# A two-layer hybrid encoder on eight cores: first transfers, GpSimd's share and the order of work around the first attention

### What is the reference?

```python
def trunk(x, p, ...):            # float32, D_MODEL 1024, 8 heads of 64, 2 kv heads, D_FF 2816
    h = x
    for i in range(2):
        z = rmsnorm(h, attn_norm_g[i]) @ w_in[i]
        q, k, v, gb, gc, u = split(z)
        q = rope(rmsnorm(q, q_norm_g[i])); k = rope(rmsnorm(k, k_norm_g[i]))
        o_attn = softmax(q @ k.T * HEAD_DIM ** -0.5) @ v
        o_conv = gb * dwconv3(gc * u, mix_conv_w[i])
        mixed = concat([rmsnorm(o_attn, attn_out_g[i]), rmsnorm(o_conv, conv_out_g[i])])
        h = h + mixed @ w_out[i]
        g, up = split(dwconv3(rmsnorm(h, ffn_norm_g[i]) @ w_up[i], ffn_conv_w[i]))
        h = h + (silu(g) * up) @ w_down[i]
        h = h + sigmoid(h @ w_ple_gate[i]) * (p[i] @ w_ple_proj[i])
    return h
```

### What does the change do?

- SyncE issues the first input pair first, then eight columns of gains of their own, the first weights, the other three input pairs, and only then the second and third weights; the rest of the vectors follows later. ScalarE and VectorE take the first splits in that order.
- GpSimd keeps only the additions near the end of a layer. VectorE makes all low parts, all cosine and sine products and the sums of squares of the mixed tiles (the first squares are written straight into the sums by ScalarE).
- The softmax scale goes into the gains of k; the maximum is written negated by the reduction itself. ScalarE normalises the first score tile of each unit, VectorE the second.
- In the first layer v's turned rows get a bank half of their own, and TensorE waits for v's low part at the first weighing and no longer before the first unit. Several operations that stood before the units (`w_low` 9 and 10, the third z split, the second mixer step) move into units 0 to 2. The input sums, their spread and the first head sums are slipped in later.
- The buffer `top` goes and 32 bytes of padding come in its place.

```diff
         flags = sb("flags", [P, N_FLAGS])
-        top, neg_top, total, inv_total = (sb(n, [P, 4]) for n in ("top", "neg_top", "total", "inv_total"))
+        neg_top, total, inv_total = (sb(n, [P, 4]) for n in ("neg_top", "total", "inv_total"))
+        sb("windows_to_64_bytes", [P, 8])
...
             for l in range(DEPTH):
-                w_in_load(l, 0)
                 if l == 0:
-                    sp.dma_start(vc[:], vec).then_inc(vec_set, 16)
+                    gains = slice(V_ATTN, V_ATTN + KT)
                     residual(0)
+                    sp.dma_start(vc[:, 0, gains], vec[:, 0, gains]).then_inc(gains_set, 16)
+                    w_in_load(l, 0)
                     residual(1)
-                    w_in_load(l, 1)
                     residual(2)
                     residual(3)
+                    w_in_load(l, 1)
                     w_in_load(l, 2)
                     sp.dma_start(mat[:], mats).then_inc(const_in, 16)
+                    sp.dma_start(vc[:, 0, KT:N_VEC], vec[:, 0, KT:N_VEC]).then_inc(vec_set, 16)
+                    sp.dma_start(vc[:, 1, :], vec[:, 1, :]).then_inc(vec_set, 16)
                     for to, of in ((flags, flags_of), (cos_sin, tables), (cos_sin_own, tables_own),
...
                 pe.wait_ge(pt_lo_made.sem, pt_lo_made.done(l, q_no(n, TILES - 1)))
+                if n == 0 and l == 0:
+                    pe.wait_ge(v_lo.sem, v_lo.done(l, 0))
                 if n:
...
                     between = {
-                        (1, 7): input_sums,
-                        (2, 1): lambda: factor_spread(l, F_IN, "C", T),
-                        (2, 6): lambda: head_sums(l, 0), (3, 0): lambda: head_sums(l, 1),
+                        (2, 0): input_sums,
+                        (2, 3): lambda: factor_spread(l, F_IN, "C", T),
+                        (2, 7): lambda: head_sums(l, 0), (3, 0): lambda: head_sums(l, 1),
                         (3, 2): lambda: head_spread(l, 0), (3, 4): lambda: head_spread(l, 1),
...
                             scores(l, 0)
-                pe.wait_ge(v_lo.sem, v_lo.done(l, 0))
+                if l:
+                    pe.wait_ge(v_lo.sem, v_lo.done(l, 0))
                 left_over = iter([(*mix_job(q), kt) for q in range(FIRST_MIX[l], N_MIX) for kt in range(KT)])
...
-                    w_high(l)
-                    act.wait_ge(vec_set, 16)
+                    act.wait_ge(gains_set, 16)
                     for t in range(KT):
...
                                              scale=vc[:, l, V_ATTN + t:V_ATTN + t + 1]).then_inc(in_hi_made.sem, 1)
-                        if t == 3 or t == 7:
+                        if t == 1:
                             w_high(l)
-                        if t == 5:
-                            square_in(l, 0)
-                            square_in(l, 1)
-                        if t == 6:
-                            square_in(l, 2)
-                    for t in range(3, KT):
+                        if t % 2 and t < 7:
+                            square_in(l, t // 2)
+                    w_high(l)
+                    square_in(l, 3)
+                    w_high(l)
+                    for t in range(4, KT):
                         square_in(l, t)
+                    act.wait_ge(vec_set, 32)
                     w_high(l)
...
                     nc.scalar.activation(probs[rows, n % 2, t, :], ps["C"][rows, t * T:(t + 1) * T], ACT.Exp,
-                                         bias=neg_top[rows, c:c + 1], scale=SCALE,
+                                         bias=neg_top[rows, c:c + 1],
                                          accum_out=total[rows, c:c + 1]).then_inc(exped.sem, 1)
+                def norm(n):
+                    c = 2 * (n % 2)
+                    act.wait_ge(inverted.sem, inverted.done(l, q_no(n, 0)))
+                    a = probs[0:QT[l], n % 2, 0, :]
+                    nc.scalar.activation(a, a, ACT.Copy, scale=inv_total[0:QT[l], c:c + 1]).then_inc(normed[0].sem, 1)
...
                     exp(0, t)
+                norm(0)
                 if l == 0:
...
                             exp(n + 1, t)
+                        norm(n + 1)
                     if n + 1 == UNITS[l]:
                         nc.scalar.activation(warm[:], eps[:], ACT.Sqrt)
-                    if n == 0 and l == 0:
+                    if n == 1 and l == 0:
                         z_high(l, 4)
...
         def _(pool):
-            for e in (*lo_made.values(), summed, z_cos, h_next[0], in_sum[1]):
+            for e in (h_next[0], in_sum[1]):
                 e.open(pool)
             nc.gpsimd.memset(eps[:], EPS).then_inc(eps_set, 1)
-            ahead = [0]
-            def w_low(l):
-                g = ahead[0]
-                if l or g == JOBS:
-                    return
-                ahead[0] += 1
-                (s, k), n, i = slot_of(g), weight_tiles_of(g) * P, g % PARTS
-                pool.wait_ge(hi_made[s].sem, hi_made[s].done(l, k))
-                nc.gpsimd.tensor_tensor(w_lo[i][:].rearrange("p k n -> p (k n)")[:, 0:n],
-                                        raw[ring_of(l, s, k)][:, 0:n],
-                                        w_hi[i][:].rearrange("p k n -> p (k n)")[:, 0:n].bitcast(F32),
-                                        ALU.subtract).then_inc(lo_made[s].sem, 1)
-            def z_cosine(l, r):
-                n, table = z_cols(l, r), cos_sin_own if l and r else cos_sin
-                pool.wait_ge(z_scaled.sem, z_scaled.done(l, r))
-                pool.wait_ge(z_hi.sem, z_hi.done(l, r - 2))
-                pool.wait_ge(z_lo.sem, z_lo.done(l, r - 2))
-                nc.gpsimd.tensor_tensor(zcos[r % 2][:, 0:n], z[r % 4][:, 0:n], table[:, 0, :],
-                                        ALU.mult).then_inc(z_cos.sem, 1)
...
                 if l == 0:
-                    ahead[0] += 1
-                    w_low(l)
-                    pool.wait_ge(lo_made["A"].sem, lo_made["A"].done(0, 0))
-                    w_low(l)
-                pool.wait_ge(tables_in, 96)
-                if l == 0:
-                    for r in range(5):
-                        z_cosine(l, r)
-                    pool.wait_ge(z_sin.sem, z_sin.done(l, 3))
-                    pool.wait_ge(z_swapped[0].sem, z_swapped[0].done(l, 11))
-                    nc.gpsimd.tensor_tensor(zrot[0], zrot[0], cos_sin[:, 1, :], ALU.mult).then_inc(z_sin.sem, 1)
-                else:
-                    z_cosine(l, 0)
-                    z_cosine(l, 1)
-                pool.wait_ge(f_summed.sem, f_summed.done(l, F_IN))
-                nc.gpsimd.memset(sum_h[:, 0:n_own], 0.0).then_inc(summed.sem, 1)
-                def add_square(k, acc):
-                    pool.wait_ge(squared.sem, squared.done(l, k))
-                    pool.wait_ge(summed.sem, summed.done(l, k + 1))
-                    nc.gpsimd.tensor_tensor(acc[:, 0:n_own], acc[:, 0:n_own], sq[:, 0:n_own],
-                                            ALU.add).then_inc(summed.sem, 1)
-                for n in range(UNITS[l]):
-                    if n == 0:
-                        nc.gpsimd.memset(sum_c[:, 0:n_own], 0.0).then_inc(summed.sem, 1)
-                    j = ATTN_SQ[l].get(n)
-                    if j is not None:
-                        add_square(2 * j, sum_h)
-                    j = CONV_SQ[l].get(n)
-                    if j is not None:
-                        add_square(2 * j + 1, sum_c)
-                add_square(6, sum_h)
-                add_square(7, sum_c)
+                    pool.wait_ge(vec_set, 32)
...
         def _(dve):
-            for e in (*emptied.values(), in_lo_made, f_inverted, f_widened, z_scaled, z_sin, z_roped, z_lo,
-                      v_lo, padded, gated, mid_gated, left, right, mixed, topped, neg_topped, inverted, normed,
+            for e in (*emptied.values(), *lo_made.values(), in_lo_made, f_inverted, f_widened, z_scaled, z_cos, summed,
+                      z_sin, z_roped, z_lo, v_lo, padded, gated, mid_gated, left, right, mixed, neg_topped, inverted,
+                      normed[1],
                       pt_lo_made, o_out, scaled, added, *up_filled, *up_left, *up_right, act_lo_made,
...
+            def add_mixed_square(l, k):
+                acc = (sum_h, sum_c)[k % 2][:, 0:W[l]]
+                dve.wait_ge(squared.sem, squared.done(l, k))
+                if k >= 3:
+                    dve.wait_ge(summed.sem, summed.done(l, k - 3))
+                nc.vector.tensor_tensor(acc, acc, sq[:, 0:W[l]], ALU.add).then_inc(summed.sem, 1)
             def pads(l, bufs):
...
+            def z_cosine(l, r):
+                n, table = z_cols(l, r), cos_sin_own if l and r else cos_sin
+                dve.wait_ge(z_scaled.sem, z_scaled.done(l, r))
+                dve.wait_ge(z_hi.sem, z_hi.done(l, r - 2))
+                dve.wait_ge(z_lo.sem, z_lo.done(l, r - 2))
+                nc.vector.tensor_tensor(zcos[r % 2][:, 0:n], z[r % 4][:, 0:n], table[:, 0, 0:n],
```

(104 more changed lines are left out.)

1 line of the change is left out of this document (added).

### What did one profiled run look like?

One profiled execution on the slowest core, in us unless ns is written; L12 is line 12 of the kernel. 1 busy time (PEld: TensorE's weight loads), 2 busy tenths in 40 slices (PEclk: granted clock), 3 DMA queues, 4 the chain that ended last, 5 costly groups with the idle time before them and its releaser, 6 DMA issues.

```text
span 885.0 us, 12173 instructions; the slowest of 8 cores (881.3 to 885.0 us)
## 1 busy us (share of the span) xinstructions
PE 849.7 (96%) x4676; PEld 722.6 (82%) x4676; DVE 557.2 (63%) x1046; ACT 334.7 (38%) x580; POOL 52.2 (6%) x47
## 2 busy tenths in 40 slices
PE   4997999989999999999999999999999989999998
PEld 2776877778888888888888888887767889999998
DVE  3568899988967777642577776433456865643521
ACT  5334556664444444321344443322223363311210
POOL 1122010020000000000000000000130010000000
PEclk9998999999999999999999999999999998999999
DMA  8243011112322223332132334422039637998962
GB/s 255 81 110 116 25 49 48 49 49 98 118 72 95 96 96 114 131 101 81 53 98 99 103 98 142 150 72 72 25 112 318 221 111 218 289 330 257 316 203 74
DMA packets 31401, 113.75 MB, mean 129 GB/s; under 512 B 4976, under 2 KB 5360, under 8 KB 31088
## 3 DMA queue, kind: packets, MB, share of 16 engines
q1 hardware_dynamic: 31344, 112.98, 40.1%
HBM read 111.22 MB, written 0.44 MB: 126 GB/s over the span
## 4 chain that ended last, share of the span: by engine, by line
PE 79%; DVE 14%; ACT 3%; issue 2%; DMA 1%; SPq 0%; POOL 0%; DVEq 0%; ACTq 0%
PE psA L510 10%; PE psB L510 10%; PE psA L500 9%; PE psA L502 9%; PE psA L501 9%; PE psB L500 9%; PE psB L502 9%; PE psB L501 9%; DVE top L1540 2%; DVE pt_lo L1557 2%; DMA h<-in_x 1%; DVE w_lo L1258 1%; PE psD L806 1%; PE psC L806 1%; PE psC L557 1%
## 5 line engine op out<-in xcount | busy, mean ns | idle before, releaser
L844 ACT CAST w_hi<-raw 128x1024 fp32r<-128x1024 f32 (+1 forms) x94 | 103.1, 1098 | 115.1 <-PE psA L502 66.0
L500 PE MATMUL psA<-in_hi,w_hi 128*128 128x512 f32 x280 | 114.6, 409 | 13.2 <-DVE in_lo L1247 13.2
L1258 DVE TENSOR_TENSOR w_lo<-raw,w_hi 128x1024 fp32r<-128x1024 f32 (+1 forms) x91 | 118.3, 1300 | 4.8 <-ACT w_hi L844 4.4
L500 PE MATMUL psB<-in_hi,w_hi 128*128 128x512 f32 x280 | 112.9, 403 | 0.0
L502 PE MATMUL psA<-in_hi,w_lo 128*128 128x512 f32 x280 | 110.7, 395 | 0.0
L501 PE MATMUL psA<-in_lo,w_hi 128*128 128x512 f32 x280 | 110.5, 394 | 0.0
L502 PE MATMUL psB<-in_hi,w_lo 128*128 128x512 f32 x280 | 109.2, 390 | 0.0
L501 PE MATMUL psB<-in_lo,w_hi 128*128 128x512 f32 x280 | 109.1, 390 | 0.0
L1088 ACT ACTIVATE mix<-mix,vc 128x512 f32<-128x512 f32 (+1 forms) x88 | 48.8, 555 | 138.3 <-DVE mix L1293 81.3
L500 PEld LDWEIGHTS psA<-in_hi,w_hi 128*128 128x128 f32 x280 | 53.7, 192 | 25.0 <-issue 12.8
L502 PEld LDWEIGHTS psA<-in_hi,w_lo 128*128 128x128 f32 x280 | 53.3, 190 | 11.6
(11 more groups left out here) (233 smaller groups left out, 1440.5 us busy)
## 6 DMA issues: line engine op xcount, KB each, us to landing
raw<-in_w_up SPq DMA_DIRECT2D x88, 512.0 KB, 3.7
raw<-in_w_down SPq DMA_DIRECT2D x32, 704.0 KB, 6.0
raw<-in_w_in SPq DMA_DIRECT2D x36, 512.0 KB, 6.2
raw<-in_w_out SPq DMA_DIRECT2D x16, 512.0 KB, 4.1
raw<-in_w_gate SPq DMA_DIRECT2D x16, 512.0 KB, 7.0
h<-in_x SPq DMA_DIRECT2D x4, 512.0 KB, 10.7
mix<-in_w_proj SPq DMA_DIRECT2D x2, 1024.0 KB, 7.9
mix<-mix SPq DMA_DIRECT2D x20, 64.0 KB, 2.0
```

Of the source, the lines that this page charges most:

```text
L500: nc.tensor.matmul(out, hi_w, hi, start=first, stop=False)
L844: nc.scalar.copy(w_hi[g % PARTS][:].rearrange("p k n -> p (k n)")[:, 0:n], raw[ring_of(l, s, k)][:, 0:n]).then_inc(hi_made[s].sem, 1)
L1258: nc.vector.tensor_tensor(w_lo[i][:].rearrange("p k n -> p (k n)")[:, 0:n], raw[ring_of(l, s, k)][:, 0:n], w_hi[i][:].rearrange("p k n -> ...
```

### What were the times without the change?

| | |
|---|---|
| median of 3 runs | 892.3 us (886.35 to 894.17) |
| the profiled execution's own time | 886.77 us |
| its span, slowest core | 885.0 us (cores: 881.3 to 885.0) |
| PE busy | 849.7 us, 96% |
| DVE busy | 557.2 us, 63% |
| ACT busy | 334.7 us, 38% |
| POOL busy | 52.2 us, 6% |
| chain that ended last | PE 79%, DVE 14%, ACT 3%, issue 2%, DMA 1% |
| 85 to 197 us (attention, layer 0) | PE 105.04, DVE 100.87, ACT 69.25, POOL 12.19 of 112 us busy |
| first job of TensorE | 12.14 to 21.3 us |
| a DVE add of 128x512 f32 (`sum_h`) | 0.69 us |
| low part of a weight tile, 128x1024 | GpSimd 2.37 and 2.56 us, DVE 1.22 us |

### What did the forecast say?

TensorE, busy for 849.7 of 885.0 us, was taken to set the end, leaving only its first-layer gaps and the low clock behind them to win. Gains of 3.5 + 5.5 + 3 = 12 us took 892.3 to 880 us, range 874 to 888.

### What happened to the run time?

Faster: a run takes 1.3% less time than it did.

The changed kernel takes 880.66 us (median of 6 runs, 880.22 to 882.44) against 893.15 us of the kernel before (median of 6, 886.35 to 894.17), timed side by side: ratio 0.987, 95% interval 0.9847 to 0.9893, or 12.5 us less. In some executions, of most kernels here, all four cores of a die, once those of both, show a lower mean granted clock than the others, down to 0.81, and the time is 896 to 1001 us; they are left out, and the rest are called comparable.

The account below looks back on a forecast made before the run.

Parts of the forecast that it names:

- The sum of 12 us: Whole kernel: 3.5 us at the start, 5.5 in the first layer's attention and 3 from the waits for pt_lo.
- The start: Kernel start: first matmul near 10.5 us, last input pair some 2 us earlier, first job over near 18; gain 3 to 4 us.
- The order of v: First layer's attention: the 4.6 us wait for v's low part and the low clock's some 3 us shrink; gain 5 to 6 us.
- The waits for pt_lo: First layer's attention units: 6.5 us of TensorE's waits in total, of which a lighter VectorE gains 3 us.
- The way to no gain that was feared: All 16 units: waiting for VectorE's reciprocal and later low weights 9 and 10 cost 0.7 us each; time stays near 891 us.
- The second layer: Second layer's attention: waits little and should not move; the added cosines may cost 0.5 us.
- the two terms for attention: First layer's attention: 5.5 us from the order of v and 3 us from shorter waits for pt_lo.

### Why was the prediction right in its sum and wrong in most of its terms?

The time was forecast at 880 us, range 874 to 888, and came out at 880.66 us. The sum of 12 us met 12.5 us, but not by its terms.

**What made the time fall.** About half of the fall is the new start of the kernel: the first input pair first, its gains apart, all input pairs ahead of the second weights, VectorE making the first low parts, and the sums slipped in later. With the start alone put into the kernel before, the time was 881.1 us, against 880.7 us of the whole change and 886.8 us of before in runs where no two cores stayed at a low clock. That is 5.7 of the 6.1 us between such runs.

The other 6 us are a state of the clock in most runs of before that were timed beside the changed kernel. In ten later runs of before two neighbouring cores had a mean clock of 0.957 to 0.965, and the kernel took 892.6 us instead of 886.8; in the one of them that was traced they stayed at a granted clock of 0.81 from about 38 to 196 us. Of the runs beside the changed kernel only the times are known; by these, five of six were of this kind. The changed kernel and its variant with one square moved had it in none of nine runs. On the chip where the parts were tried, the kernel before had it in 10 of 28 runs, the start alone in none of 7, and the order of v alone in 5 of 9. So the order of v does not take it away. That the start does is likely and not shown: if chance alone had spread the ten over these 35 runs of before and of the start alone, the seven would all be without it about once in 14 times (an estimate from these counts). Before itself varied as much: it had the state in 9 of 20 runs, an unchanged copy timed beside them in 1 of 8, and before in two more comparisons in 1 of 26. Whether the transfers or the later places of the sums matter for it is open too.

**The start, forecast to give 3 to 4 us, was right in mechanism and too small.** The first matmul was forecast near 10.5 us and came at 10.46. The first job of 24 matmuls was to be over near 18 us; its last matmul began at 17.5 us instead of 21.3. What was left out is that the sums of squares, which TensorE waited 1.4 us for, come earlier too, and that the clock in the stretch behind that wait rises. Busy time by stretch of the kernel before (the stretch, its length, busy us and instructions of TensorE, its weight loads, VectorE, ScalarE and GpSimd, granted clock, DMA share, GB/s):

```profile
20.00:28.00 8.00, 7.02 (x30) 5.16 (x28) 6.93 (x8) 4.27 (x7) 2.56 (x1) 1.00 0.70 231
28.00:36.00 8.00, 7.41 (x34) 6.45 (x35) 3.55 (x6) 3.15 (x6) 0.00 (x0) 0.79 0.21 68
```

and with the start alone changed:

```profile
20.00:28.00 8.00, 8.00 (x40) 6.54 (x39) 5.95 (x9) 3.81 (x6) 0.00 (x0) 1.00 0.66 227
28.00:36.00 8.00, 8.00 (x49) 6.99 (x48) 4.82 (x9) 3.81 (x7) 0.00 (x0) 1.00 0.19 68
```

No idle time, and 1.00 where 0.79 was: the term measures 5 to 6 us (5.1 at the first and at the last attention unit, 5.7 in time). The new transfers and splits with the sums at their old places gave 882.3 us, the new places with the old transfers 884.3 us.

**The order of v, forecast to give 5 to 6 us, failed.** TensorE's wait of 4.6 us for v's low part did go, and the clock stayed at 1.00 there. But the operations of VectorE moved out of that gap were only deferred. With this order alone put into the kernel before, the first attention unit ended 5.0 us earlier, the fifth only 0.8 us, and the time was 886.0 us against 886.8 (889.8 against 892.6 in runs with two cores at 0.81). TensorE's waits for pt_lo, the low part of the transposed probabilities, rose from 6.5 to 10.2 us. Of the 4.2 us lost between these units, 2.6 were lost also on the two cores whose clock stayed at 1.00; 1.6 came with a fall of the clock behind a wait of 2.2 us.

**The waits for pt_lo, forecast to shrink by 3 us with a lighter VectorE, grew from 6.5 to 8.6 us.** The forecast took them for VectorE's load alone and left out that the order of v adds to them: it took them to 10.2 us by itself. With everything changed they were 1.6 us less than that. VectorE did lose the negation and half of the normalisation, and its gating product fell from 1413 to 687 ns without GpSimd. The gain of that is small: from the fifth to the last unit the changed kernel needs 74.1 us, and 74.9 us both before and with the order of v alone. VectorE now waits for ScalarE's high weights, 6.9 us in total where it was 0.2 us. ScalarE has the normalisation in its queue ahead of them. VectorE's waits before, from 85 to 197 us (us in total, times, longest):

```profile
DVE w_lo L1258 <- ACT w_hi L844: 0.2, 1, 0.2
```

and after, from 74 to 187 us:

```profile
DVE w_lo L1223 <- ACT w_hi L859: 6.9, 7, 1.1
DVE inv_total L1541 <- ACT probs L1003: 3.9, 13, 0.5
```

So the traces read as if the chain from scores to split probabilities, which passes through both engines, sets the pace of a unit, more than VectorE's load. Neither the split normalisation nor GpSimd's absence was tried by itself.

**What the sum left out.** The start alone leads by 5.1 us at the first attention unit and the order of v alone by 5.0, the whole change by 7.6: 2.5 us are missing before attention. A new wait of TensorE stands there, 1.7 us at 49.3 us for the square of the fourth z tile, followed by the clock of 0.50. VectorE, which now makes the cosine product too, takes it and a low weight part ahead of the rotary sum, and ScalarE's square stands behind the split that waits for that sum (start us, us):

```profile
46.88 2.51 ACT L892 CAST k_hi<-zcos 64x512 fp32r<-64x512 f32 x4 [3.79 <-DVE zcos L1346]
49.42 1.04 ACT L859 CAST w_hi<-raw 128x1024 fp32r<-128x1024 f32 x1
50.37 0.63 ACT L903 ACTIVATE mix<-mix 128x512 f32<-128x512 f32 x1
```

That this wait and the clock behind it are all of the 2.5 us is not shown. Moving the square alone gave 880.0 us: two waits of 1.3 us took its place, and the last operation of the first unit began at 84.9 us instead of 85.1.

**The way to no gain that was feared** was a new wait of some 0.7 us in each of the 16 units, 11 us together. From the first to the last unit the changed kernel needs 102.3 us and the one before 100.6: 1.7 us more. By the fifth unit 2.5 us are lost, 1.0 us of them with a fall of the clock to 0.50 at 90 us that core 0 did not have, and 0.8 us are won back behind it. The second layer, forecast not to move, did not: from the last unit to the end both need 691.7 us.

**Why the number was still right.** By luck. Of the two terms for attention, 8.5 us, next to nothing came on top of the start alone (880.7 against 881.1 us). This was offset by 2 us more at the start and by 6 us from a state of the clock that the profiled execution of before does not show: it took 886.8 us where the median, from which the sum was taken off, was 892.3 us.

### What carries over to other kernels?

Before summing waits, compare the profiled execution's time with the median: here they differed by half the gain, and what made the difference was not in the trace. The gain at the start of the chain was kept to the end (5.1 us at the first unit and at the last), while the gain got by deferring a busy engine's work lasted only until that work was due (5.0 us at the first unit, 0.8 at the fifth). Two gains from different places need not add up: here 2.5 us of their sum were gone before attention began. On eight cores the slowest sets the time, so a fall of the clock has to go from all cores to be worth its full price.

### What was not expected of the hardware?

- A granted clock of 0.81 on exactly two neighbouring cores (0 and 1, 2 and 3, 4 and 5, or 6 and 7); in the one run of it that was traced, for about 160 us in the middle of dense work, lifted again while the work went on as densely. The Trainium skill, page "TensorE: Matmul & The Clock Gate", section "Part 1: The HAM clock gate", names a peak-current limiter with a clock of 13/16 (0.8125) that takes the whole die. The level agrees with the records. The reach does not in these runs: the two other cores of the die kept a mean clock of 0.988 to 0.994, one of them with 1.00 from 100 to 120 us, where the pair had 0.81, and the measurement decides.
- The fall to 0.50 changes from core to core of one run at the same place of the program. In the changed kernel seven cores had it between 50 and 70 us and core 2 did not; four had it between 80 and 100 us. Core 2, with neither, took 874.8 us; core 7, with both, 879.0 us.
- With only the order of v changed, two cores kept a clock of 1.00 all through: 876.7 and 877.8 us, where the same program took up to 884.4 us on the others.
